# Sparse attention: four buffers of turned weights instead of two, and each unit's values mixed two units behind its transposes

### What is the reference?

```python
s_c = q_blk @ k_cmp * scale + bias;  p_c = _masked_softmax(s_c, dist_c >= 0)
o_c = p_c @ v_cmp
...
p_s = _masked_softmax(s_s, (dist_s >= 0)[:, :, None])
o_s = jnp.einsum('bgrqk,bgqkd->bgrqd', p_s.astype(v_sel.dtype), v_sel)
...
p_w = _masked_softmax(s_w, mask_w)
o_w = jnp.einsum('bgrqk,bgkd->bgrqd', p_w.astype(v_w.dtype), v_w)
return g_blk[..., 0:1] * o_c + g_blk[..., 1:2] * o_s + g_blk[..., 2:3] * o_w
```

### What does the change do?

Two more `pT` buffers lie in the scratch of the weights `p` (slots 9 and 10, which no unit uses). The mix stands two units behind the transposes: step u mixes unit u - 2, step 0 of a head mixes unit 7 of the head before, and step 1 its unit 8. ScalarE's copy waits for the mix four units back. The order of every other engine is as before.

```diff
--- before.py
+++ after.py
@@ -1117,7 +1117,7 @@
         ntop = k.sb(ctx, "at_ntop", [P, NU, TC])
         total = k.sb(ctx, "at_total", [P, NU, TC])
         factor = k.sb(ctx, "at_factor", [P, NU, TC])
-        pT = [k.sb(ctx, f"at_pT{s}", [P, SEQ]) for s in range(2)]
+        pT = [k.sb(ctx, f"at_pT{s}", [P, SEQ]) for s in range(2)] + [halves[:, NU + s, :] for s in range(2)]
         cpT = k.sb(ctx, "at_cpT", [P, SEQ])
         spare = k.sb(ctx, "at_spare", [P, 2])
         router = FoldedRouters(k, ctx)
@@ -1226,7 +1226,7 @@
                     if u < len(UNITS):
                         br, c = UNITS[u]
                         for kk in range(c + 1):
-                            last = pe.matmul(o_ps[s][:, c * P:(c + 1) * P], values[:, br, kk, :], pT[u % 2][:, kk * P:(kk + 1) * P],
+                            last = pe.matmul(o_ps[s][:, c * P:(c + 1) * P], values[:, br, kk, :], pT[u % 4][:, kk * P:(kk + 1) * P],
                                              start=(u == 0), stop=False, skip_group_check=True)
                     else:
                         last = pe.matmul(o_ps[s][:, :], cvalues[:], cpT[:], start=False, stop=True, skip_group_check=True)
@@ -1243,17 +1243,18 @@
                             project(h + 1, 1 - s, 2 + u // 2)
                         if u in (6, 7) and not (isinstance(h, int) and h >= HEADS - 2):
                             project(h + 2, s, u - 6)
-                        if u:
-                            mix(h, s, u - 1)
+                        if u >= 2:
+                            mix(h, s, u - 2)
                         elif after_first(h):
-                            mix(h - 1, 1 - s, NU - 1)
+                            mix(h - 1, 1 - s, NU - 2 + u)
 
                 for u in range(3):
                     scores(0, 0, u)
                 for part in range(2):
                     project(1, 1, part)
                 pairs(pe, head)
-                mix(HEADS - 1, 1, NU - 1)
+                for u in (NU - 2, NU - 1):
+                    mix(HEADS - 1, 1, u)
 
             @block.scalar
             def _(act):
@@ -1279,11 +1280,11 @@
                 def keep_turned(h, u):
                     act.wait_ge(S["turned"], h * NU + (u + 1))
                     if u < len(UNITS):
-                        if u >= 2 or after_first(h):
-
-                            act.wait_ge(S["mixed"], h * NU + (u - 1))
+                        if u >= 4 or after_first(h):
+
+                            act.wait_ge(S["mixed"], h * NU + (u - 3 if u >= 4 else u - 4))
                         n = (UNITS[u][1] + 1) * P
-                        act.activation(pT[u % 2][:, 0:n], tr[u % 2][:, 0:n], ACT.Copy).then_inc(S["pT_ready"], 1)
+                        act.activation(pT[u % 4][:, 0:n], tr[u % 2][:, 0:n], ACT.Copy).then_inc(S["pT_ready"], 1)
                     else:
                         if after_first(h):
                             act.wait_ge(S["mixed"], h * NU)
```

### What did one profiled run look like?

The page is one execution under the profiler, slowest core; times in us unless marked ns, Lnnn a source line. Parts: engine busy times, 40 slices in busy tenths (PEclk is TensorE's granted clock), DMA queues, the critical chain, the costliest instruction groups (busy, mean ns, idle before and its releaser), DMA issues. The chain is left out here.

```text
span 1817.1 us, 23095 instructions
## 1 busy us (share of the span) xinstructions
PE 1708.8 (94%) x8522; PEld 974.9 (54%) x8522; DVE 815.5 (45%) x2082; ACT 438.1 (24%) x1063; POOL 113.7 (6%) x141
## 2 busy tenths in 40 slices
PE   6999999999999999999999888889899899999987
PEld 3666565577667888756333232323368455644432
DVE  6566764525666555463222121222555363333324
ACT  3323223215552000014011010101222351322221
POOL 1100000000101000000000000000100000011100
PEclk9999999999999999999999999999999899999999
DMA  9856462901111422489999999999512225899995
GB/s 365 323 189 250 173 250 100 324 13 45 66 57 68 170 88 93 164 332 348 421 427 427 426 425 427 426 428 426 226 47 77 93 109 227 321 418 424 425 426 205
DMA packets 64509, 465.50 MB, mean 256 GB/s; under 512 B 10343, under 2 KB 11687, under 8 KB 43024
## 3 DMA queue, kind: packets, MB, share of 16 engines
q1 hardware_dynamic: 51456, 395.62, 54.0%
q0 software_dynamic: 11792, 64.28, 9.1%
q10 hardware_dynamic: 1152, 4.19, 0.6%
HBM read 455.44 MB, written 25.59 MB: 265 GB/s over the span
## 5 line engine op out<-in xcount | busy, mean ns | idle before, releaser
L2498 PE MATMUL moe_ps<-moe_up,moe_hg 128*64 128x512 f32 x1520 | 356.7, 595 | 44.0 <-DMA moe_up<-in_exp_gate 20.8
L2498 PEld LDWEIGHTS moe_ps<-moe_up,moe_hg 128*64 128x64 f32 x1520 | 109.7, 137 | 243.3 <-issue 185.8
L2537 PE MATMUL moe_ps<-moe_down,moe_midT 128*64 128x512 f32 x720 | 161.1, 596 | 3.9 <-DVE moe_midT L2652 3.9
L571 PE MATMUL mx_pair<-hT,hg_w 128*128 128x512 f32 x336 | 149.0, 596 | 0.0
L2677 DVE TENSOR_TENSOR x<-x,moe_ps 128x512 f32<-128x512 f32 (+1 forms) x112 | 62.0, 554 | 180.2 <-PE moe_ps L2469 180.2
L2623 ACT ACTIVATE moe_sig<-moe_ps 128x512 f32<-128x512 f32 (+1 forms) x32 | 15.7, 491 | 505.2 <-PE moe_ps L2498 505.1
L2662 DVE SCALAR_TENSOR_TENSOR moe_res<-moe_ps,moe_route_slot_share,moe_gain 128x512 f32<-128x512 f32 x64 | 45.1, 746 | 157.8 <-PE moe_ps L2537 157.8
L571 PEld LDWEIGHTS mx_pair<-hT,hg_w 128*128 128x128 f32 x336 | 62.1, 190 | 72.4 <-issue 71.5
L2537 PEld LDWEIGHTS moe_ps<-moe_down,moe_midT 128*64 128x64 f32 x720 | 49.0, 137 | 94.8 <-issue 87.6
L220 DVE CUSTOM_DVE_ANT_0 rest_w<-rest_w,onT 128x1024 f32<-128x1024 f32 x80 | 92.6, 1218 | 10.0 <-DMA rest_w<-in_mod_late 10.0
L2469 PE MATMUL moe_ps<-moe_res,moe_pair_placed 128*64 128x512 f32 (+1 forms) x448 | 92.8, 489 | 0.0
(11 more groups left out here) (507 smaller groups left out, 2655.6 us busy)
## 6 DMA issues: line engine op xcount, KB each, us to landing
moe_down<-in_exp_down SPq DMA_DIRECT2D x44, 2048.0 KB, 36.5
moe_up<-in_exp_up SPq DMA_DIRECT2D x31, 2048.0 KB, 40.0
moe_up<-in_exp_gate SPq DMA_DIRECT2D x31, 2048.0 KB, 36.1
moe_up<-in_exp_in SPq DMA_DIRECT2D x31, 2048.0 KB, 24.0
rest_w<-in_mod_second POOLq DMA_DIRECT2D x7, 2560.0 KB, 14.8
hg_w<-in_w_hg SPq DMA_DIRECT2D x32, 512.0 KB, 6.6
rest_w<-in_mod_rest POOLq DMA_DIRECT2D x8, 2048.0 KB, 8.4
xn<-in_w_merge SPq DMA_DIRECT2D x32, 512.0 KB, 4.5
```

Of the source, the lines that this page charges most:

```text
L571: last = pe.matmul(proj[bank][:, :], w[s][:, kc, :], k.hT[:, kc, :], start=(kc == 0), stop=(kc == KC - 1))
L2498: last = pe.matmul(self.up_ps[u][e * SLOTS:(e + 1) * SLOTS, :], self.hg[m % 2][:, kc, e * SLOTS:(e + 1) * SLOTS], part, start=(kc == 0), s ...
L2537: last = pe.matmul(self.res_ps[side][e * SLOTS:(e + 1) * SLOTS, :], self.midT[:, f, e * SLOTS:(e + 1) * SLOTS], w[:, e, side * 512:(side + ...
```

### How fast was the old version?

| what | value |
|---|---|
| time, median of 3 runs | 1820.07 us (1819.71 to 1820.57) |
| the profiled execution | 1818.94 us, span 1817.1 us |
| attention proper, 402 to 558 us | all eight heads |
| 480 to 500 us, one head: TensorE busy | 20.00 of 20.00 us |
| the same: VectorE, ScalarE busy | 12.41, 10.43 us |
| 540 to 558 us, mostly the last head: TensorE busy | 14.30 of 18.00 us |
| the same: VectorE, ScalarE busy | 14.03, 8.39 us |
| granted TensorE clock in both | 1.00 |

### What was predicted before the run?

The prediction took TensorE to bound the stage while projections last, VectorE the last head. Stalls of 7.2 us in six heads plus 0.6 us at the end made 7.8 us slower: 1827.8 us, range 1823.5 to 1831.

### Did it help?

New time over old: 1.0036, so close to no change.

The changed kernel takes 1828.41 us, the median of seven runs (1823.98 to 1833.07), against 1820.12 us (1819.62 to 1822.42) for the kernel before: the medians lie 8.3 us apart. The ratio of the runs is 1.0036, 95% interval 1.0026 to 1.0047, which is 4.7 to 8.6 us slower. The profiled execution took 1825.77 us with a span of 1823.9 us.

What follows compares the result with a forecast made beforehand.

Steps and rivals of the forecast that it cites:

- The removed wait is worth nothing: Weight loads on TensorE: their 5.0 us wait for copied weights falls mostly behind streaming matmuls, so no gain was counted.
- The copy slips, and with it unit 3: VectorE, after unit 8's late mix: output copy slips from 464.29 to about 466.62, unit 3's scaling ends at 468.55 us.
- About 1.2 us in each of six heads, 7.2 us: TensorE ahead of unit 3's transposes: stands about 1.2 us in six heads with predecessor and step 1 projection, 7.2 us.
- 0.6 us more at the last head's end: Last head's end: unit 6's mix, six matmuls, comes after the last transposes instead of in an idle stretch, 0.6 us more.
- The way to the other side: Attention: all 5.0 us of waits come back, VectorE's delay is made up before unit 3's transposes, 1815 us; chance faster 0.06.

### Why was the prediction right, and where a term of it was not?

**Main cause.** Each head runs in nine units of work, 0 to 8, and the mix is a unit's matmul with the values. The change put the mix of the compressed branch (unit 8, a head's last) behind a 1.7 us stretch of projection in the next head. VectorE's copy of the finished head's output stands in its program ahead of the work for unit 3, so it and all behind it waited 2.20 to 2.35 us where it had waited for nothing, and TensorE, which before had no idle time where these waits now fall, stood for about 1 us in each of six. In two of them GpSimd's staging of values, which waits for the same mix, held TensorE up as well. With that mix alone put ahead of the projection again, the changed kernel took 1820.31 us, against 1828.41 us as changed and 1819.97 us before; with that mix alone put behind the projection, the kernel before took 1827.31 us. In the traces the attention takes 156.63 us before, 164.65 us as changed and 156.49 us with that mix put ahead again, so the six holes cost 8.2 us together.

**The time.** Forecast 1827.8 us, measured 1828.41 us. The attention grew by 8.0 us in the traces, and the sum was 7.8 us. Two of its terms were off in opposite directions: the six holes cost 8.2 us and not 7.2, and the last head's end brought 0.1 us less and not 0.6 us more. That the sum came out so near is partly luck.

**"The removed wait is worth nothing": held.** The wait of weight loads for copied weights fell from 5.0 to 1.7 us, but with the four buffers and the deeper mix, and unit 8's mix in its old place, the attention takes 156.49 us against 156.63. Most of these waits fell where the matmuls before were still streaming: 3.6 of the 5.0 us lie between 402 and 535 us, and there TensorE's matmuls have no idle time at all in the trace before.

**"The copy slips, and with it unit 3": held.** Foreseen was the copy's start 1.09 us after that of the mix's record (465.53 to 466.62), and the end of unit 3's scaling 1.93 us after the copy's start; measured are 1.16 us (469.08 to 470.24) and 1.94 us (to 472.18). The Trainium skill, "PSUM — Partial Sum Buffer", section "Engine vs sequencer instructions", states that VectorE's queue is strictly first in, first out. The trace agrees: the logits of unit 4 had their scores at 467.52 and started at 470.86, behind the copy.

**"About 1.2 us in each of six heads, 7.2 us": a little small.** Five head periods grew from 20.03 to 21.45 us on average, 1.42 us each. In the fourth head, from which the forecast was worked out, TensorE was ready for unit 3's transposes at 470.92 us (its records before start at 470.70 and take 0.22 us of the stream) and started them at 472.24: 1.32 us against 1.17 foreseen. The rest is in the hand-overs: the copy starts 0.07 us later behind the mix than foreseen, and the 0.06 us from the scaling's end to the transposes had been left out. The sum also overlooked that GpSimd's staging of values waits for the same mix in two heads. With VectorE's copy moved one step later, which takes its waits away, TensorE still idles 0.95 and 0.92 us for the staging, and the attention is 2.1 us longer than before. In the changed kernel both delays overlap in those heads (1.37 and 1.83 us more for the period, against 1.16 to 1.37 us in heads without staging), so that the omission costs the forecast little; in the kernel before with the mix alone moved, TensorE idled 1.7 us twice for the staging.

**"0.6 us more at the last head's end": this step failed.** The prediction added the mix of unit 6, which now comes behind the last transposes, to the time. It does come there, and from these transposes to the merge's first matmul it is 0.63 us longer (4.25 against 3.62 us). But the last transposes come 0.77 us earlier, counted from the first, in the kernel that has the deeper mix and unit 8's mix in its old place: 152.24 against 153.01 us. Work that is put off was counted where it arrives and not where it left. The lead is there from the first head on: the compressed unit's transposes come 0.55 to 0.77 us earlier in every head (0.68 us in the first), about the length of unit 6's mix (six records of 0.11 us), which has moved behind them. That the last head, where TensorE waits for VectorE, keeps this lead is measured; how VectorE comes by it was not taken apart.

**The way to the other side**, that the 5.0 us of waits come back and VectorE makes up its delay, did not come about: from the copy's start to the end of unit 3's scaling, 1.94 us in the fourth head, VectorE has only 0.17 us of idle time, so it had nothing to make its delay up with ahead of the transposes that wait for it.

### What carries over to other kernels?

When a software pipeline is made deeper, follow every consumer of the stage that moves, not only the one whose wait is to go: here a copy on an engine with idle time to spare, and a staging on another, stood behind the moved matmul and handed the delay back to the full engine. A shift by one unit is not one unit long: whatever else stands in that step (here a quarter projection, 1.7 us) goes ahead of it. Look for a hole in the matmul stream before counting a wait of weight loads as a cost: here such waits fell by 3.3 us and the stage kept its length.

### What did the runs show that was not expected?

The Trainium skill, "Perfetto Trace Analysis", section "Optimization Strategy", says that the same gap, repeating on the engine that should be saturated, can mean too few buffers. Here such gaps, 0.93 to 1.16 us in each of six heads, came with four buffers in place of two, were gone with four buffers and one mix put back, and came with two buffers when that mix alone was moved (0.50 to 1.71 us). The number of buffers was not the cause; the order on the engine was.

A second one: of two kernels whose attention differs by 0.1 us (the kernel before and the changed one with the mix put back), the times of single runs on one chip still lie between 1815.64 and 1824.75 us. A difference of 2 us, as that of the later copy (interval 1.1 to 5.6 us), is read more closely from the length of the stage in the trace (158.77 against 156.63 us) than from the times.
